# Splitting the next head's projection into pieces between the attention batches

## The chip, the cores and the metric

The kernel runs on all 8 cores of one Trainium2 chip, each core with its own half of one of four sequences: core 2b + half works on the 16 query blocks of 128 tokens of batch b whose index has that parity. Nothing is exchanged between the cores. The metric is the device time in microseconds of the slowest core, the median of several executions.

## What is computed

One block of a streaming encoder on x of shape (4, 4096, 1024): differential attention with 8 heads, a convolution branch, a gated merge of the two, and a feed-forward layer, each half closed by a layer norm. The part that matters here is the attention. Each head has two query and two key vectors of 64 per token, and a value of 128:

```python
q = apply_rope(q.reshape(B, S, N_HEADS, 2, HEAD_DIM), cos, sin)
k = apply_rope(k.reshape(B, S, N_HEADS, 2, HEAD_DIM), cos, sin)
...
    s = jnp.einsum('bhcqd,bhckd->bhcqk', qb, kb).astype(jnp.float32) * scale
    mask = k_chunk[None, :] <= q_chunk[:, None]
    s = jnp.where(mask, s, neg)
    p = jax.nn.softmax(s, axis=-1)
    a = p[:, :, 0] - lam * p[:, :, 1]
    outs.append(jnp.einsum('bhqk,bhkv->bhqv', a.astype(v.dtype), v[:, :, :kend]))
...
att = rms_norm(att, subln_g[l]) * (1.0 - lam_init)
...
mixed = jnp.einsum('bsd,de->bse', g_att * att + g_conv * conv, w_out[l])
```

Query block i (128 tokens) sees the keys of blocks 0 to i, with a mask by chunks of 64 tokens in the last one.

## The kernel before

The program is written instruction by instruction for each engine. A helper (`do`, `group`, `dma`) works out from the tiles read and written which semaphores the engine has to wait for, emits that wait, and emits the instruction. Each engine then executes its own list in the order in which the Python code emitted it. So the order of the Python calls is the order of the work; there is no planner.

The stages of the span are: the loads and the convolution branch (up to about 630 us), the projection of head 0 (up to 731 us), the eight heads of attention (up to about 2160 us), and the output projection with the feed-forward layer (to the end).

**A head of attention.** For head h the program runs through 16 query blocks j. Block j of a core sees 2j + 2 key blocks of 128 tokens. They are cut into batches: batches of kind "r" with up to 4 unmasked key blocks, and one last batch of kind "s" with the two key blocks that need a mask. So j = 0 has one batch, j = 1 and 2 have two, and j = 15 has nine. For each batch:

- `qk` (L646): TensorE multiplies keys and queries, 8 matmuls of 128 columns for a full batch, into one of two pairs of PSUM banks.
- `ex` (L662, or L669 to L673 with the mask): ScalarE takes the exponential out of PSUM into `PT`.
- `pvmm` (L682): TensorE multiplies with the values and sums over all batches of the block in banks 4 and 5.

In the loop over the batches (L755), `qk` of the next batch is emitted before `pvmm` of this one. After the last batch of a block, `normalize` (L687) copies the sums from banks 4 and 5 on ScalarE (L692) and runs six operations on VectorE (L693 to L701).

**The projection of the next head.** While head h attends, Q, K and V of head h + 1 are computed by `proj_block` (L575): one call per block of 128 tokens, 32 per head. Even token blocks need K and V only (256 columns), odd ones Q too (384 columns). A call holds 8 matmuls (L584) that sum over the 1024 inputs in PSUM bank 6, a copy of V (L587) and two products for the rotary embedding (L597, L599) on VectorE, two operations on GpSimd (L601, L603) that finish the rotation, and, put on a list for later, a closure `finish_block` that transposes K and Q on TensorE into bank 7 (L606, L608) and copies them out on VectorE (L610, L613). `flush_proj(1)` runs all closures of that list but the newest.

Two calls are made per query block j: `proj_block(h + 1, 2j)` in the first batch, after `pvmm`, and `proj_block(h + 1, 2j + 1)` in the last batch, after `normalize`. Each has a `flush_proj(1)` before it.

**The previous head.** From head 1 on, `att_transpose` (L714) also runs in the first batch of each block, ahead of the projection: it transposes a block of the previous head's result on TensorE into bank 7 (L715), and VectorE copies it out to `attT` (L717). At the end of a head, `flush_proj(0)` finishes the projection, `gates_merge` (L720) multiplies gates for the previous head on TensorE (L727) and merges, and `finalize_head` (L705) scales the head's result.

Head 0 has no `att_transpose`, and head 7 has no projection. Weights of the heads (`wqkv`, `wg`) are loaded by DMAs that GpSimd issues at the ends of heads.

Of the kernel before, what the change touches and what calls it, by code (L numbers as in the profile page):

```python
# [11 lines left out]
ALU = mybir.AluOpType  # L12
# [3 lines left out]
KC = 8  # L16
# [97 lines left out]
def build_program(stop_after=None, skip_b=False, max_j=NO):  # L114
# [33 lines left out]
    bankR = [Res() for _ in range(8)]  # L148
# [4 lines left out]
    ident_b = sb("ident_b", [128, 128], BF16)  # L153
# [12 lines left out]
    xT_bf = esX.enter_context(nc.sbuf_tensor("xT_bf", [128, KC, SEQ], BF16))  # L166
    cosT = esX.enter_context(nc.sbuf_tensor("cosT", [128, NB, 32], F32))
    sinT = esX.enter_context(nc.sbuf_tensor("sinT", [128, NB, 32], F32))

    xTR = Res()  # L170
    cmR = [[Res() for _ in range(4)] for _ in range(KC)]
    constR = Res()
# [33 lines left out]
    def sb0(name, shape, dtype):  # L206
# [8 lines left out]
    tabR = Res()  # L215
# [3 lines left out]
                                      in1=invf[:, :].unsqueeze(1).to_broadcast([128, NB, 32]), op=ALU.mult),  # L219
       reads=[constR], writes=[angR])  # L220

    def range_reduced_sin(dst):
# [27 lines left out]
       reads=[lamR, constR], writes=[lamR])  # L250
    do(DVE, lambda e: e.tensor_tensor(out=lamc[:, 4:5], in0=lamc[:, 2:3], in1=lamc[:, 3:4], op=ALU.subtract),
       reads=[lamR], writes=[lamR])
# [6 lines left out]
       reads=[constR], writes=[constR])  # L259
    do(DVE, lambda e: e.tensor_scalar(out=mb[:, :], in0=mb[:, :], scalar1=-30000.0, scalar2=None, op0=ALU.mult),  # L260
       reads=[constR], writes=[constR])
    do(DVE, lambda e: e.tensor_reduce(out=lamc[:, 6:7], in_=posbf[:, :], axis=AX.X, op=ALU.min),
       reads=[constR], writes=[lamR])
# [64 lines left out]
    for c in ([] if skip_b else range(KC)):  # L328
        dg = diag[c % 2]
        dgR = diagR[c % 2]  # L330
        for k in range(31):
            do(DVE, lambda e, k=k, c=c, dg=dg: e.tensor_scalar(
                out=dg[:, k, :], in0=ident_f[:, :], scalar1=pv[:, 64 + c * 31 + k:64 + c * 31 + k + 1], scalar2=None,
# [3 lines left out]
        for grp in range(5):  # L337
# [7 lines left out]
            else:  # L345
# [3 lines left out]
            wr = wglR[c // 4]  # L349
# [3 lines left out]
                  for k in range(KC)]  # L353
# [3 lines left out]
                                          start=(k == 0), stop=(k == KC - 1)) for k in range(KC)]  # L357
# [3 lines left out]
               reads=[bankR[2 + pa]], writes=[sgbR[pa]], extra=[t_pv])  # L361
# [4 lines left out]
            else:  # L366
# [5 lines left out]
               reads=[bankR[pa], sgbR[pa]], writes=[ubR], extra=[t_pv])  # L372
            if grp == 0:
                do(DVE, lambda e: e.tensor_tensor(out=ub[:, :, 0:32], in0=ub[:, :, 0:32],
                                                  in1=hv[:, :].unsqueeze(2).broadcast_to([128, NO, 32]), op=ALU.mult),
# [131 lines left out]
    wqkvR = [Res(), Res()]  # L507
# [63 lines left out]
    def flush_proj(keep):  # L571
        while len(proj_pending) > keep:
            proj_pending.pop(0)()

    def proj_block(h, tb):  # L575
        hb = h % 2
        w = wqkv[hb]
        own = (tb % 2 == 1)
        j = tb // 2
        c0 = 0 if own else 128  # L580
        pb = pcount[0] % NRB
        pcount[0] += 1
        pps = P8[:, 6, :]
        group(PE, [lambda e, k=k: e.matmul(pps[:, c0:384], xT_bf[:, k, tb * 128:(tb + 1) * 128], w[:, k, c0:384],  # L584
                                           start=(k == 0), stop=(k == KC - 1)) for k in range(KC)],
              reads=[xTR, wqkvR[hb]], writes=[bankR[6]])
        do(DVE, lambda e: e.tensor_copy(out=VX[hb][:, tb, 0:128], in_=pps[:, 256:384]),  # L587
           reads=[bankR[6]], writes=[VXR[hb][tb]])
        nco = 4 if own else 2
        cs = slice(0, 4) if own else slice(2, 4)  # L590
        T = pps[:, c0:256].rearrange("p (c t d) -> p c t d", c=nco, t=2)
        cosb = cosT[:, tb, :].unsqueeze(1).unsqueeze(1).to_broadcast([128, nco, 2, 32])
        sinb = sinT[:, tb, :].unsqueeze(1).unsqueeze(1).to_broadcast([128, nco, 2, 32])
        RA = ra[pb][:, :].rearrange("p (c t d) -> p c t d", c=4, t=2)
        RB = rb[pb][:, :].rearrange("p (c t d) -> p c t d", c=4, t=2)
        QK = qk_tm[pb][:, :].rearrange("p (c t d) -> p c t d", c=4, t=2)
        do(DVE, lambda e: e.tensor_tensor(out=RA[:, cs], in0=T, in1=cosb, op=ALU.mult),  # L597
           reads=[bankR[6], tabR], writes=[rabR[pb]])
        do(DVE, lambda e: e.tensor_tensor(out=RB[:, cs], in0=T, in1=sinb, op=ALU.mult),  # L599
           reads=[bankR[6], tabR], writes=[rabR[pb]])  # L600
        do(POOL, lambda e: e.tensor_tensor(out=QK[:, cs, 0, :], in0=RA[:, cs, 0, :], in1=RB[:, cs, 1, :], op=ALU.subtract),  # L601
           reads=[rabR[pb]], writes=[qkR[pb]])
        do(POOL, lambda e: e.tensor_tensor(out=QK[:, cs, 1, :], in0=RB[:, cs, 0, :], in1=RA[:, cs, 1, :], op=ALU.add),  # L603
           reads=[rabR[pb]], writes=[qkR[pb]])
        def finish_block():
            fns = [lambda e: e.transpose(misc_bf[:, 0:128], qk_tm[pb][:, 128:256], ident_b[:, :])]  # L606
            if own:
                fns.append(lambda e: e.transpose(misc_bf[:, 128:256], qk_tm[pb][:, 0:128], ident_b[:, :]))  # L608
            group(PE, fns, reads=[qkR[pb], constR], writes=[bankR[7]])
            do(DVE, lambda e: e.tensor_copy(out=KT[hb][:, tb * 128:(tb + 1) * 128], in_=misc_bf[:, 0:128]),  # L610
               reads=[bankR[7]], writes=[KTR[hb][tb]])
            if own:
                do(DVE, lambda e: e.tensor_copy(out=QT[hb][:, j * 128:(j + 1) * 128], in_=misc_bf[:, 128:256]),  # L613
                   reads=[bankR[7]], writes=[QTR[hb][j]])
        proj_pending.append(finish_block)

    class Batch:
        pass
# [131 lines left out]
    for h in range(NHEADS):  # L750
        if h + 2 < NHEADS:
            load_wqkv(h + 2)
        batches = make_batches(h)
        qk(batches[0])
        for i, b in enumerate(batches):  # L755
            ex(b)
            if i + 1 < len(batches):
                qk(batches[i + 1])
            pvmm(b)
            if b.first and h > 0:  # L760
                att_transpose(b.j)
            if b.first and h + 1 < NHEADS:
                flush_proj(1)
                proj_block(h + 1, 2 * b.j)
            if b.last:
                normalize(b)
                if h + 1 < NHEADS:
                    flush_proj(1)
                    proj_block(h + 1, 2 * b.j + 1)
        flush_proj(0)  # L770
        if h > 0:
            gates_merge(h - 1)
            load_wg(h)
        finalize_head()
# [263 lines left out]
```

How the kernel before makes its waits and increments, by code:

```python
    def wait(self, deps):  # L39
        for src, val in deps:
            if src is self and self.is_pe:
                continue
            if self.seen.get(src, 0) >= val:
                continue
            self.e.wait_ge(src.sem, val)
            self.seen[src] = val
# [1 line left out]
    def sig(self, ins):  # L48
        ins.then_inc(self.sem, 1)
        self.cnt += 1
        return (self, self.cnt)
# [52 lines left out]
def dma(queue, dq, out, in_, reads=(), writes=(), extra=()):  # L104
    queue.wait(_deps(reads, writes, extra))
    ins = queue.e.dma_start(out=out, in_=in_)
    ins.then_inc(dq.sem, 16)
    dq.cnt += 16
    t = (dq, dq.cnt)
    _upd(t, reads, writes)
    return t
```

## Time and profile before

| | |
|---|---|
| time of the runs | 2965.52, 2974.14 and 3099.78 us, median 2974.14 us |
| the profiled execution: time of the slowest core | 2959.67 us |
| its span, from the first to the last instruction (core 0) | 2958.5 us |
| spans of the eight cores | 2931.0 to 2958.5 us |
| granted TensorE clock, mean by core | 0.898 to 0.905 |
| TensorE busy (matmuls) | 2098.6 us, 71% |
| VectorE busy | 1047.2 us, 35% |
| ScalarE busy | 1063.6 us, 36% |
| GpSimd busy | 343.1 us, 12% |
| the chain that ended last, by engine | TensorE 49%, VectorE 15%, ScalarE 15%, DMA 10%, issue 10% |

The profile is that of the slowest core. Its engines are PE (TensorE matmuls), PEld (TensorE weight loads), DVE (VectorE), ACT (ScalarE), POOL (GpSimd) and SP. A granted clock of 1.00 is 2.4 GHz, 0.50 is 1.2 GHz. Matmuls overlap each other in the array, so a busy time of PE adds up their lengths where they do not, and the starts of successive groups say more than the lengths.

### The profile page before, as it was taken

To read this page: it belongs to the slowest core of one execution; us is meant where nothing else is said; L and a number is where in the kernel's file an instruction comes from. 1 tells how busy PE (TensorE), PEld (TensorE's weight loads), DVE (VectorE), ACT (ScalarE), POOL (GpSimd) and SP (SyncE) were. 2 spreads that over 40 slices of the span, in tenths; PEclk is the share of its full clock that TensorE was granted. 3 is DMA by queue.
4 is the path that set the end of the run, shared out by engine and by line. 5 is a ranking of instruction groups with operands and counts; after the bars stand their busy time and mean duration, and the time that the engine had idled before them with its cause. 6 is when DMAs were issued, how large, how long until landed. Compare 5 with 4: busy or idle time off the path is not lost.

```text
span 2958.5 us, 45644 instructions; the slowest of 8 cores (2931.0 to 2958.5 us)
## 1 busy us (share of the span) xinstructions
PE 2098.6 (71%) x16097; PEld 1124.4 (38%) x16160; DVE 1047.2 (35%) x3098; ACT 1063.6 (36%) x1467; POOL 343.1 (12%) x717
## 2 busy tenths in 40 slices
PE   0799996555776777777777777777635868878675
PEld 0344442223454544445444454445412323323232
DVE  3132323514424243342433425331223262443513
ACT  0111112420565645556465564657513112120210
POOL 1000003113112111111111111100000001000000
PEclk9999997879998989999898999986777989989788
DMA  9300001030001020010201000000084858667554
GB/s 135 56 1 1 1 1 29 1 29 7 6 2 12 2 19 2 3 17 2 19 2 14 6 2 8 2 8 1 8 154 60 128 111 122 109 125 118 100 86 85
DMA packets 125662, 117.68 MB, mean 40 GB/s; under 512 B 43904, under 2 KB 119168, under 8 KB 125312
## 3 DMA queue, kind: packets, MB, share of 16 engines
q0 software_dynamic: 119824, 95.43, 23.5%
q1 hardware_dynamic: 5616, 19.33, 1.9%
q8 instruction: 134, 2.20, 0.3%
q14 instruction: 88, 0.72, 0.1%
HBM read 201.78 MB, written 8.39 MB: 71 GB/s over the span
## 4 chain that ended last, share of the span: by engine, by line
PE 49%; DVE 15%; ACT 15%; DMA 10%; issue 10%; DVEq 1%; another core or an unknown queue 1%; POOL 1%; ACTq 0%; SPq 0%; POOLq 0%
PE P L381 8%; PE P L584 7%; DMA W<-w_ff 7%; PE P L938 6%; ACT PT L662 6%; PE P L682 5%; PE P L918 5%; PE P L727 4%; PE P L646 3%; PE P L355 2%; PE P L351 2%; DVE ra L597 2%; ACT PTd L669 2%; ACT PTd L671 2%; PE P L471 2%
## 5 line engine op out<-in xcount | busy, mean ns | idle before, releaser
L662 ACT ACTIVATE PT<-P,cst 128x1024 bf16<-128x1024 f32 (+1 forms) x512 | 529.2, 1058 | 250.2 <-PE P L646 247.0
L584 PE MATMUL P<-wqkv,xT_bf 128*128 128x256 bf16 (+1 forms) x2048 | 349.5, 317 | 74.5 <-DVE KT L610 42.8
L682 PE MATMUL P<-VX,PT 128*128 128x129 bf16 x3840 | 325.5, 228 | 96.8 <-ACT PT L662 91.2
L918 PE MATMUL P<-h1T,W 128*128 128x512 bf16 x1000 | 254.8, 417 | 91.6 <-ACT hr L923 43.5
L682 PEld LDWEIGHTS P<-VX,PT 128*128 128x128 bf16 x3840 | 240.0, 101 | 167.8 <-issue 149.2
L938 PE MATMUL P<-W,hidT 128*128 128x512 bf16 x1004 | 230.1, 388 | 37.1 <-DMA W<-w_ff 28.4
L584 PEld LDWEIGHTS P<-wqkv,xT_bf 128*128 128x128 bf16 x2048 | 194.0, 102 | 164.1 <-issue 106.3
L646 PE MATMUL P<-QT,KT 64*128 64x128 bf16 x4352 | 247.9, 227 | 4.2 <-ACT sC L732 4.2
L381 PE MATMUL P<-ubuf,diag 128*128 128x512 bf16 x992 | 229.3, 394 | 15.7 <-DVE ubuf L370 15.7
L693 DVE RECIPROCAL nst<-Oc 128x2 f32<-128x2 f32 x128 | 21.3, 166 | 568.2 <-ACT Oc L692 568.2
L601 POOL TENSOR_TENSOR qk_tm<-ra,rb 128x64 bf16<-128x64 f32 (+1 forms) x256 | 98.8, 386 | 976.7 <-DVE attT L717 558.3
L918 PEld LDWEIGHTS P<-h1T,W 128*128 128x128 bf16 x1024 | 105.7, 105 | 239.8 <-issue 143.4
L646 PEld LDWEIGHTS P<-QT,KT 64*128 64x128 bf16 x4352 | 133.2, 97 | 116.0 <-issue 75.8
L938 PEld LDWEIGHTS P<-W,hidT 128*128 128x128 bf16 x1024 | 100.8, 99 | 165.3 <-issue 51.3
L923 ACT ACTIVATE hr<-P,cst 128x512 f32<-128x512 f32 x128 | 87.6, 687 | 203.6 <-PE P L918 192.1
L925 DVE TENSOR_TENSOR hidT<-hr 128x512 bf16<-128x512 f32 x128 | 88.3, 692 | 203.5 <-ACT hr L923 203.5
L381 PEld LDWEIGHTS P<-ubuf,diag 128*128 128x128 bf16 x992 | 97.6, 99 | 147.4 <-issue 35.0
L587 DVE CAST VX<-P 128x128 bf16<-128x128 f32 x256 | 73.8, 288 | 188.2 <-PE P L584 143.6
L847 ACT ACTIVATE bmv<-bmv,cst 128x1 f32<-128x1 f32 x32 | 9.4, 294 | 360.3 <-DVE bmv L845 360.3
L606 PE MATMUL P<-ident_b,qk_tm 128*128 128x128 bf16 x256 | 57.0, 223 | 114.0 <-DVE attT L717 84.1
L682 PE MATMUL P<-VX,PTd 128*128 128x129 bf16 x512 | 54.6, 234 | 115.6 <-ACT PTd L673 115.4
L106 POOL DMA_DIRECT2D W<-w_ff x64 | 56.0, 877 | 694.6 <-PE P L918 409.4
(131 smaller groups left out, 2350.3 us busy)
## 6 DMA issues: line engine op xcount, KB each, us to landing
W<-w_ff POOLq DMA_DIRECT2D x64, 1024.0 KB, 9.3
xT_bf<-xT POOLq DMA_DIRECT2D x16, 512.0 KB, 31.8
xo<-xown SPq DMA_DIRECT2D x16, 512.0 KB, 5.8
y<-r SPq DMA_DIRECT2D x16, 512.0 KB, 2.6
wqkv<-w_in POOLq DMA_DIRECT2D x24, 256.0 KB, 10.6
wgl<-w_in POOLq DMA_DIRECT2D x4, 1024.0 KB, 26.5
wg<-w_in POOLq DMA_DIRECT2D x16, 256.0 KB, 7.6
wpw<-w_pw POOLq DMA_DIRECT2D x2, 1024.0 KB, 11.6
```

Of the source, the lines that this page charges most:

```text
L381: fc = [lambda e, k=k: e.matmul(y_ps.rearrange("p (b t) -> p b t", t=128), dg[:, k, :], ub[:, 4 * tg:4 * tg + 4, 2 + k:2 + k + 128], start ...
L584: group(PE, [lambda e, k=k: e.matmul(pps[:, c0:384], xT_bf[:, k, tb * 128:(tb + 1) * 128], w[:, k, c0:384], start=(k == 0), stop=(k == KC ...
L587: do(DVE, lambda e: e.tensor_copy(out=VX[hb][:, tb, 0:128], in_=pps[:, 256:384]), reads=[bankR[6]], writes=[VXR[hb][tb]])
L601: do(POOL, lambda e: e.tensor_tensor(out=QK[:, cs, 0, :], in0=RA[:, cs, 0, :], in1=RB[:, cs, 1, :], op=ALU.subtract), reads=[rabR[pb]], wr ...
L646: fns.append(lambda e, c=c, i=i, s_=s_: e.matmul(P8[:, 2 * b.buf + c, i * 128:(i + 1) * 128], KT[hb][64 * c:64 * c + 64, s_ * 128:(s_ + 1) ...
L662: do(ACT, lambda e: e.activation(out=pt[:, :, 0:n * 128], in_=stv[:, :, 0:n * 128], func=AF.Exp, bias=cst[:, 0:1], scale=0.125), reads=bk ...
L682: fns.append(lambda e, c=c, i=i, s_=s_: e.matmul(P8[:, 4 + c, 0:129], b.pt[:, c, i * 128:(i + 1) * 128], VX[hb][:, s_, 0:129], start=(b.fi ...
L727: group(PE, [lambda e, k=k: e.matmul(P8[:, bnk, :].rearrange("p (b t) -> p b t", t=128), wg[:, k, off:off + 128], rhs[k], start=(k == 0), ...
L918: group(PE, [lambda e, c=c: e.matmul(P8[:, hb_, :], W1[wi][:, c, fl * 128:(fl + 1) * 128], h1T[:, c, :], start=(c == 0), stop=(c == KC - 1 ...
L923: do(ACT, lambda e: e.activation(out=hr[f % 2][:, :], in_=P8[:, hb_, :], func=AF.Relu, bias=cst[:, 0:1], scale=1.0), reads=[bankR[hb_], co ...
L925: do(DVE, lambda e: e.tensor_tensor(out=hidT[:, f, :], in0=hr[f % 2][:, :], in1=hr[f % 2][:, :], op=ALU.mult), reads=[hrR[f % 2]], writes= ...
L938: fns.append(lambda e, tbl=tbl, fl=fl, f=f: e.matmul(P8[:, tbl, :], hidT[:, f, tbl * 128:(tbl + 1) * 128], W2[wi][:, fl, :], start=(g8 == ...
```

## The change

The body of `proj_block` becomes `proj_pieces`, which returns four functions in place of emitting everything. Each emits two of the eight matmuls. The first one makes the wait that stood before the group, the last one signals and emits the work on VectorE and GpSimd as before. The matmuls, their operands, the PSUM bank and the closures for the transposes stay what they were.

In the loop over the batches, the first batch of block j makes a list of ten steps for head h + 1: a flush, the four pieces of token block 2j, a flush, and the four pieces of token block 2j + 1. Every batch of block j, after its `pvmm`, takes an equal share of what is left, rounded up. With one batch it takes all ten; with two, five each; with three, 4, 3, 3; with five, two each; with nine, two in the first and one in each other. In the last batch the share is emitted before `normalize`, where the projection stood after it.

```diff
-    def proj_block(h, tb):
+    def proj_pieces(h, tb):
...
-        group(PE, [lambda e, k=k: e.matmul(pps[:, c0:384], xT_bf[:, k, tb * 128:(tb + 1) * 128], w[:, k, c0:384],
-                                           start=(k == 0), stop=(k == KC - 1)) for k in range(KC)],
-              reads=[xTR, wqkvR[hb]], writes=[bankR[6]])
-        do(DVE, lambda e: e.tensor_copy(out=VX[hb][:, tb, 0:128], in_=pps[:, 256:384]),
-           reads=[bankR[6]], writes=[VXR[hb][tb]])
...
+        rd, wr = [xTR, wqkvR[hb]], [bankR[6]]
+
+        def mm(e, k):
+            return e.matmul(pps[:, c0:384], xT_bf[:, k, tb * 128:(tb + 1) * 128], w[:, k, c0:384],
+                            start=(k == 0), stop=(k == KC - 1))
+
+        def piece0():
+            PE.wait(_deps(rd, wr, []))
+            mm(PE.e, 0)
+            mm(PE.e, 1)
...
+        def piece3():
+            mm(PE.e, 6)
+            t = PE.sig(mm(PE.e, 7))
+            _upd(t, rd, wr)
+            after_mm()
+
+        def after_mm():
+            do(DVE, lambda e: e.tensor_copy(out=VX[hb][:, tb, 0:128], in_=pps[:, 256:384]),
+               reads=[bankR[6]], writes=[VXR[hb][tb]])
...
+            proj_pending.append(finish_block)
+        return [piece0, piece1, piece2, piece3]
+
+    def proj_block(h, tb):
+        for p_ in proj_pieces(h, tb):
+            p_()
...
             if b.first and h + 1 < NHEADS:
-                flush_proj(1)
-                proj_block(h + 1, 2 * b.j)
+                qpieces = [lambda: flush_proj(1)] + proj_pieces(h + 1, 2 * b.j) + \
+                          [lambda: flush_proj(1)] + proj_pieces(h + 1, 2 * b.j + 1)
+                nb_left = 1 + (2 * b.j + 3) // 4
+            if h + 1 < NHEADS:
+                take = -(-len(qpieces) // nb_left)
+                nb_left -= 1
+                for _ in range(take):
+                    qpieces.pop(0)()
             if b.last:
                 normalize(b)
-                if h + 1 < NHEADS:
-                    flush_proj(1)
-                    proj_block(h + 1, 2 * b.j + 1)
```

The projection of head 0, ahead of the attention, still calls `proj_block` and emits the same instructions in the same order.

## Rows read from the trace of the kernel before

**Rows 1.** Busy us (instructions) in a stretch: heads 1 to 6; then clock, DMA share, GB/s
```profile
891.00:1972.00 1081.00, 790.24 (x8807) 501.82 (x8804) 422.79 (x1706) 610.11 (x834) 169.67 (x409) 0.95 0.08 8
```

**Rows 2.** Groups by line, whole span: busy us, mean ns, idle time before and its releasers
```profile
L606 PE MATMUL P<-ident_b,qk_tm 128*128 128x128 bf16 x256 | 57.0, 223 | 114.0 <-DVE attT L717 84.1 <-POOL qk_tm L603 15.6 <-DVE QT L613 12.2
```

**Rows 3.** Timeline inside a block of head 2: start us, length us, engine, line
```profile
1209.51 0.63 PE L682 MATMUL P<-VX,PT 128*128 128x129 bf16 x8 [0.46 <-ACT PT L662]
1210.07 0.41 PE L646 MATMUL P<-QT,KT 64*128 64x128 bf16 x8
1210.51 0.63 PE L682 MATMUL P<-VX,PT 128*128 128x129 bf16 x8
...
1210.65 2.12 ACT L662 ACTIVATE PT<-P,cst 128x1024 bf16<-128x1024 f32 x2 [0.29 <-PE P L646]
...
1211.91 0.63 PE L682 MATMUL P<-VX,PT 128*128 128x129 bf16 x8 [0.43 <-ACT PT L662]
```

**Rows 4.** Timeline between two blocks with many batches, head 2
```profile
1202.39 0.39 PE L682 MATMUL P<-VX,PTd 128*128 128x129 bf16 x4 [1.02 <-ACT PTd L673]
1202.63 0.22 PE L606 MATMUL P<-ident_b,qk_tm 128*128 128x128 bf16 x1
...
1202.75 1.46 PE L584 MATMUL P<-wqkv,xT_bf 128*128 128x384 bf16 x8
...
1203.34 1.11 ACT L662 ACTIVATE PT<-P,cst 128x1024 bf16<-128x1024 f32 x1
1203.41 0.17 DVE L693 RECIPROCAL nst<-Oc 128x2 f32<-128x2 f32 x1 [7.74 <-ACT Oc L692]
...
1204.59 0.63 PE L682 MATMUL P<-VX,PT 128*128 128x129 bf16 x8
...
1205.02 0.22 DVE L610 COPY KT<-P 128x128 bf16<-128x128 bf16 x1
...
1205.29 0.28 DVE L587 CAST VX<-P 128x128 bf16<-128x128 f32 x1
...
1206.00 0.42 DVE L599 TENSOR_TENSOR rb<-P,sinT 128x256 f32<-128x256 f32 x1
1206.35 0.21 DVE L717 COPY attT<-P 128x128 bf16<-128x128 bf16 x1
...
1206.70 0.22 PE L606 MATMUL P<-ident_b,qk_tm 128*128 128x128 bf16 x1 [0.97 <-DVE attT L717]
1206.76 1.03 PE L584 MATMUL P<-wqkv,xT_bf 128*128 128x256 bf16 x8
...
1207.73 0.41 PE L646 MATMUL P<-QT,KT 64*128 64x128 bf16 x8
1207.90 0.29 DVE L587 CAST VX<-P 128x128 bf16<-128x128 f32 x1 [0.65 <-PE P L584]
...
1208.25 2.12 ACT L662 ACTIVATE PT<-P,cst 128x1024 bf16<-128x1024 f32 x2 [2.47 <-PE P L646]
```

**Rows 5.** Timeline between two blocks with two batches, head 1: TensorE
```profile
1092.47 1.46 PE L584 MATMUL P<-wqkv,xT_bf 128*128 128x384 bf16 x8 [0.35 <-DVE rb L599]
...
1095.93 0.22 PE L606 MATMUL P<-ident_b,qk_tm 128*128 128x128 bf16 x1 [0.97 <-DVE attT L717]
```

**Rows 6.** Timeline between two blocks with many batches, head 0
```profile
857.44 0.39 PE L682 MATMUL P<-VX,PTd 128*128 128x129 bf16 x4 [1.02 <-ACT PTd L673]
...
863.11 2.12 ACT L662 ACTIVATE PT<-P,cst 128x1024 bf16<-128x1024 f32 x2 [2.28 <-PE P L646]
```

**Rows 7.** Timeline at the end of head 2: TensorE
```profile
1230.20 0.39 PE L682 MATMUL P<-VX,PTd 128*128 128x129 bf16 x4 [1.40 <-ACT PTd L673]
...
1235.90 16.62 PE L727 MATMUL P<-xT_bf,wg 128*128 128x512 bf16 x64
```

**Rows 8.** Busy us in two stretches: projection of head 0; a part of head 7
```profile
664.00:708.00 44.00, 23.67 (x170) 15.27 (x171) 19.13 (x77) 0.00 (x0) 13.69 (x36) 1.00 0.00 1
1990.00:2010.00 20.00, 13.58 (x135) 8.91 (x133) 5.08 (x24) 12.98 (x21) 0.00 (x0) 0.50 0.01 2
```

More of the change, by code:

```diff
@@ L583, in proj_block @@
         pps = P8[:, 6, :]
-        group(PE, [lambda e, k=k: e.matmul(pps[:, c0:384], xT_bf[:, k, tb * 128:(tb + 1) * 128], w[:, k, c0:384],
-                                           start=(k == 0), stop=(k == KC - 1)) for k in range(KC)],
-              reads=[xTR, wqkvR[hb]], writes=[bankR[6]])
-        do(DVE, lambda e: e.tensor_copy(out=VX[hb][:, tb, 0:128], in_=pps[:, 256:384]),
-           reads=[bankR[6]], writes=[VXR[hb][tb]])
-        nco = 4 if own else 2
-        cs = slice(0, 4) if own else slice(2, 4)
@@ L591, in proj_block @@
[L591 to L614, printed above, removed]
@@ L615, in proj_block, with piece1, piece2 @@
-        proj_pending.append(finish_block)
+        rd, wr = [xTR, wqkvR[hb]], [bankR[6]]
[6 more added lines that the diff above has]
+            mm(PE.e, 1)
+        def piece1():
+            mm(PE.e, 2)
+            mm(PE.e, 3)
+        def piece2():
+            mm(PE.e, 4)
+            mm(PE.e, 5)
@@ new lines, in piece3, with finish_block @@
+        def piece3():
[6 more added lines that the diff above has]
+               reads=[bankR[6]], writes=[VXR[hb][tb]])
+            nco = 4 if own else 2
+            cs = slice(0, 4) if own else slice(2, 4)
+            T = pps[:, c0:256].rearrange("p (c t d) -> p c t d", c=nco, t=2)
+            cosb = cosT[:, tb, :].unsqueeze(1).unsqueeze(1).to_broadcast([128, nco, 2, 32])
+            sinb = sinT[:, tb, :].unsqueeze(1).unsqueeze(1).to_broadcast([128, nco, 2, 32])
+            RA = ra[pb][:, :].rearrange("p (c t d) -> p c t d", c=4, t=2)
+            RB = rb[pb][:, :].rearrange("p (c t d) -> p c t d", c=4, t=2)
+            QK = qk_tm[pb][:, :].rearrange("p (c t d) -> p c t d", c=4, t=2)
+            do(DVE, lambda e: e.tensor_tensor(out=RA[:, cs], in0=T, in1=cosb, op=ALU.mult),
+               reads=[bankR[6], tabR], writes=[rabR[pb]])
+            do(DVE, lambda e: e.tensor_tensor(out=RB[:, cs], in0=T, in1=sinb, op=ALU.mult),
+               reads=[bankR[6], tabR], writes=[rabR[pb]])
+            do(POOL, lambda e: e.tensor_tensor(out=QK[:, cs, 0, :], in0=RA[:, cs, 0, :], in1=RB[:, cs, 1, :], op=ALU.subtract),
+               reads=[rabR[pb]], writes=[qkR[pb]])
+            do(POOL, lambda e: e.tensor_tensor(out=QK[:, cs, 1, :], in0=RB[:, cs, 0, :], in1=RA[:, cs, 1, :], op=ALU.add),
+               reads=[rabR[pb]], writes=[qkR[pb]])
+            def finish_block():
+                fns = [lambda e: e.transpose(misc_bf[:, 0:128], qk_tm[pb][:, 128:256], ident_b[:, :])]
+                if own:
+                    fns.append(lambda e: e.transpose(misc_bf[:, 128:256], qk_tm[pb][:, 0:128], ident_b[:, :]))
+                group(PE, fns, reads=[qkR[pb], constR], writes=[bankR[7]])
+                do(DVE, lambda e: e.tensor_copy(out=KT[hb][:, tb * 128:(tb + 1) * 128], in_=misc_bf[:, 0:128]),
+                   reads=[bankR[7]], writes=[KTR[hb][tb]])
+                if own:
+                    do(DVE, lambda e: e.tensor_copy(out=QT[hb][:, j * 128:(j + 1) * 128], in_=misc_bf[:, 128:256]),
+                       reads=[bankR[7]], writes=[QTR[hb][j]])
+            proj_pending.append(finish_block)
```

## The prediction, before the change was run

> **What bounds the kernel now.** Read first the busy time by stage [rows 1]. In heads 1 to 6, 1081 us of the span, TensorE is busy 790 us and ScalarE 610 us, with the clock at 0.95. Nobody is full, so the time sits in waits between the two. The groups by line then name one: the transposes of L606 leave TensorE idle 114.0 us, 84.1 of it behind the copy into `attT` [rows 2]. The rest is read from the timeline, in two places.
>
> *Inside a block j* the work is a loop of two batches [rows 3]. P·V issues at 1209.51; QK follows at 1210.07; the exponential on it starts at 1210.65, where ScalarE had been idle 0.29 us; two exponentials take 2.12 us; P·V of the second next batch issues at 1211.91, after 0.43 us of idle TensorE. So two batches take 2.40 us, and the loop is a chain: exponential, P·V, QK, exponential. TensorE has some 0.2 us free per batch, ScalarE 0.14.
>
> *Between block j and j+1* the chain breaks [rows 4]. I count from the issue of the last P·V of a block with many batches (1202.39 = 0). The projection of 384 columns starts at 0.36 and lasts 1.46; beside it VectorE starts the six operations of `normalize` (1.02), then copies KT (2.63), and does V and RoPE (last product at 3.61) and the `attT` copy (3.96). TensorE's transpose gets through at 4.31, the projection of 256 columns follows, QK issues at 5.34 and the third exponential starts at 5.86, after ScalarE was idle 2.47 us. That idle time, once per block, is what the change can reach.
>
> **The change, part by part.** The projection's instructions stay the same in number and size, on every engine; no DMA is moved, POOL keeps its own order (the RoPE pairs and, between heads, the weight loads), and SP has nothing here. What moves is TensorE's order, and with it VectorE's: `normalize` is now emitted after the pieces of the last batch. VectorE therefore holds its six operations behind V and RoPE of the last block, which wait for TensorE's last piece; behind `normalize` waits the `attT` copy, and behind that the transpose on TensorE, since both use bank 7.
>
> *Large j (9 and up: one piece falls to the last batch, transposes and one piece to the first), heads 1 to 6.* A piece is a quarter of a block: 1.46/4 = 0.37, or 1.03/4 = 0.26 us. The steps, all from [rows 4]: the last piece runs from 0.24 to 0.61; V follows 0.17 after it, as 1207.90 follows 1207.73 (0.78); the last RoPE product 0.71 after that (1205.29 to 1206.00), so 1.49; `normalize` starts 0.35 later, as the copy does there (1.84), and takes the 1.61 us between 1203.41 and 1205.02, so the `attT` copy starts at 3.45; the transpose 0.35 later at 3.80; piece, QK, and 0.52 from QK to exponential (1207.73 to 1208.25) give 3.86, 4.12, 4.64. The next P·V still waits for its own exponential and issues at 2.20 as now. So the third exponential starts 5.86 - 4.64 = 1.22 us earlier. The wait of [rows 2] does not go away: now `normalize`, not the projection's evictions, is late.
>
> The other pieces are paid for inside: three of 0.26, three of 0.37, and the pair of transposes (0.12, 1202.63 being 0.24 after the P·V, to 1202.75): 2.0 us. TensorE waits 1.02 us before the last P·V of every block for the masked exponentials (the first row of [rows 4]), which hides the two pieces ahead of it (0.74). Of the remaining 1.26, in a loop of two batches, the piece behind the first P·V delays that loop's QK by its length, while the other lies in TensorE's 0.43 us of idle time [rows 3]: half is paid, 0.63. Bounds: nothing (the idle time takes all) and the full 2.0. I take the half, since the chain of [rows 3] has room for one piece per loop. Net: -1.22 + 0.63, about -0.5 to -0.6; taken as -0.5.
>
> *Small j (0 to 2: one or two batches).* Here the last batch takes the whole 384-column block, as now, and only `normalize` moves. Now the transpose comes 3.46 us after the block's start [rows 5]. After, by the same steps: block 1.46, V 1.63, last product 2.34, `normalize` 2.69 to 4.30, copy, transpose at 4.65: +1.2 us at each of three boundaries.
>
> *In between (j 3 to 8).* Two or three pieces fall to the last batch; the values lie between these ends, and I take the middle, +0.3, for each of six.
>
> *End of a head.* Now the gates' first matmul starts 5.70 us after the last P·V [rows 7]. After: `normalize` from 1.84 to 3.45, the KT copy there, the second pair of transposes 0.35 later at 3.80, and the gates at 3.96: -1.7 us.
>
> Sum of a head from 1 to 6: 3 x 1.2 + 6 x 0.3 - 6 x 0.5 - 1.7 = +0.7 us; six heads +4.
>
> *Head 0* has no `att_transpose`, so there TensorE does not wait for `normalize`. Now its third exponential starts 863.11 - 857.44 = 5.67 us after the last P·V [rows 6]; after, the transpose goes right behind the P·V (2.20 + 0.56), piece, QK, exponential: 3.60. That is -2.07 + 0.63 = -1.4 at six boundaries, half of it (-0.7) at the six in between, nothing at the three small ones, and the head's end -1.7: -14 us. Head 7 projects nothing and stays.
>
> *The clock.* Taking a dense burst apart could cost clock. In the projection ahead of head 0, with TensorE busy 23.67 of 44 us in bursts with gaps of over 1 us, the granted clock is 1.00 (2.4 GHz); in head 7, without projection, it is 0.50 (1.2 GHz) for 20 us although TensorE is busy 13.58 of them [rows 8]. The matmuls of the projection, even in pieces, are what heads 0 to 6 have and head 7 lacks, so I cost the clock at nothing. The Trainium skill ("TensorE: Matmul & The Clock Gate", section "HAM oscillation — how this bites in real kernels") speaks against this change: it advises to run all K tiles of a tile in one go, because short bursts with waits between let the clock fall back each time. By that rule the time would be that of the second rival; the first stretch of [rows 8], bursts with waits at full clock, does not bear it out here.
>
> Sum: +4 - 14 = -10 us against the profiled execution, 2959.67 to 2950 us. That execution lies 14 us (0.5%) below the median of the runs, 2974.14, from which the same sum gives 2964. I forecast the middle, 2957 us.
>
> **Rivals.** *First, faster:* all seven heads go like head 0, because the `attT` copy is not held up. -14 x 7 = -98 in all: 2862 us. For it: six boundaries per head hold 2.47 us of idle ScalarE, and most of 1081 us lies in heads 1 to 6. Against it: VectorE works in the order written, as every row of [rows 4] shows (KT, V and RoPE all stand behind `normalize`, though their inputs were there). Pieces hidden wholly are a smaller form: -0.63 at six boundaries and half at six, seven heads, another -40: 2910 us.
>
> *Second, slower:* the clock falls. The stalls ahead of the transposes grow at small j, and no burst is longer than a piece at large j. TensorE is busy 790 of 1081 us in heads 1 to 6 [rows 1]; at half the clock that work would fill 1.46 of the stretch, so whatever share of it runs at 1.2 GHz becomes 46% longer. A quarter of it: 0.25 x 1081 x 0.46 = +124, 3074 us. It decides from a share of some 14% (69 us: 59 for 2% and the 10 of the gain). For it stands head 7 [rows 8], against it the projection ahead of head 0.
>
> *Third, slower:* each piece lies on the path at full length, 2.0 in place of 0.63. +1.37 at six boundaries and half at six, seven heads: +86, 3036 us. For it: the loop has no slack in its chain [rows 3]. Against it: two loops are interleaved, and TensorE's 0.43 us idle would have to stay empty.
>
> **How the numbers follow.** The forecast has 0.73, the first rival with its smaller form 0.13, the second 0.07, the third 0.07. A measurement of this kernel can tell about 2% (59 us) from no change. Faster by over that is the first rival's (0.13), slower the two others' (0.14), within it the forecast (0.73). The range goes down to 2900 (the smaller form of the first rival, from the lower basis) and up to 3015, halfway into the third.
>
> **What would show it.** Right: in heads 1 to 6 the interval between blocks about 1 us longer for the first blocks and 0.5 shorter for the last, head 0 shorter by some 14 us; the idle time before the transpose behind `att_transpose` still put down to the `attT` copy, with `normalize` ahead of it on VectorE; the loop of two batches at about 2.65 to 2.75 us where pieces lie in it. Wrong: the interval at small j unchanged (VectorE's order did not matter), the loop still 2.40 (pieces hidden) or near 3 (paid in full), or a granted clock in heads 1 to 6 far from 0.95.

## The result and the profile after

The changed kernel takes **3103.43 us** (median of 10 runs, 3090.12 to 3167.99) against 2971.80 us of the kernel before: 1.046 times as long, with an interval of 1.043 to 1.048. The profiled execution is 3103.27 us (span 3102.1 us, core 5), 143.6 us above that of the kernel before. The ratios here leave out runs in which the cores of one die were slowed by a lower clock, so 1.046 is not the quotient of the two medians.

The busy time by stage says where to look. The columns are those of [rows 1]; the stretches are head 0 and heads 1 to 6, from the first `normalize` to the last.

```profile
742.50:871.82 129.32, 104.12 (x1353) 68.19 (x1353) 54.09 (x226) 90.46 (x122) 23.29 (x60) 1.00 0.01 2
885.78:2104.07 1218.29, 896.66 (x8728) 550.07 (x8728) 437.33 (x1666) 605.34 (x822) 166.25 (x402) 0.81 0.06 6
```

ScalarE and GpSimd do what they did in [rows 1]. TensorE's matmuls are nearly as many (8728 records against 8807, in stretches that are not cut quite alike), but their busy time went from 790 to 897 us, and the granted clock from 0.95 to **0.81**. In head 0, whose projection is split in the same way, it is 1.00.

The groups by line (columns of [rows 2]) name the wait that grew:

```profile
L629 PE MATMUL P<-ident_b,qk_tm 128*128 128x128 bf16 x256 | 64.4, 251 | 177.3 <-DVE attT L745 150.0
```

84.1 us behind the `attT` copy have become 150.0. The timeline between two blocks with many batches of head 2 (columns of [rows 4], the same kind of boundary) shows it beside a second wait:

```profile
1225.52 0.39 PE L710 MATMUL P<-VX,PTd 128*128 128x129 bf16 x4
1225.75 0.49 PE L587 MATMUL P<-wqkv,xT_bf 128*128 128x384 bf16 x2
1226.17 0.41 PE L674 MATMUL P<-QT,KT 64*128 64x128 bf16 x8
...
1227.07 0.42 DVE L622 TENSOR_TENSOR rb<-P,sinT 128x256 f32<-128x256 f32 x1
1227.41 0.15 DVE L721 RECIPROCAL nst<-Oc 128x2 f32<-128x2 f32 x1
1227.72 0.63 PE L710 MATMUL P<-VX,PT 128*128 128x129 bf16 x8 [1.14 <-ACT PT L690]
1228.18 0.22 PE L743 MATMUL P<-ident_b,att 128*128 128x128 bf16 x1
1228.34 0.56 DVE L726 SCALAR_TENSOR_TENSOR A<-Oc,nst,dd 128x128 f32<-128x128 f32 x1
1229.22 0.22 DVE L745 COPY attT<-P 128x128 bf16<-128x128 bf16 x1
1229.59 0.22 PE L629 MATMUL P<-ident_b,qk_tm 128*128 128x128 bf16 x1 [1.19 <-DVE attT L745]
...
1230.48 1.11 ACT L690 ACTIVATE PT<-P,cst 128x1024 bf16<-128x1024 f32 x1 [1.90 <-PE P L674]
```

Here TensorE waits twice within 4 us. The **first wait** is 1.14 us for the next block's exponential: in [rows 4] the 1.46 us of the projection, behind the same P·V, filled that place. The **second wait** is 1.19 us behind the `attT` copy (0.97 in [rows 4]): that copy stands behind `normalize`, and `normalize` (from 1227.41) now behind the RoPE product. At the small j it grows to 2.70 and 2.83 us (0.97 in [rows 5]). Counted from the last P·V, the third exponential comes at 4.96, against 5.86 in [rows 4]. So the path across this boundary did become shorter, as predicted.

What can follow a boundary is shown by the next one (last P·V at 1238.58). Its first wait is again 1.14 us, its second one 0.99:

```profile
1242.66 0.26 PE L629 MATMUL P<-ident_b,qk_tm 128*128 128x128 bf16 x1 [0.99 <-DVE attT L745]
```

Cut into windows of 1.7 us, with the same columns as in the table of stages above:

```profile
1238.00:1239.70 1.70, 1.06 (x14) 0.60 (x14) 0.29 (x2) 0.92 (x3) 0.00 (x0) 1.00 0.00 0
1239.70:1241.40 1.70, 0.62 (x9) 0.65 (x9) 1.29 (x5) 1.70 (x2) 0.49 (x2) 0.91 0.00 0
1241.40:1243.10 1.70, 0.71 (x6) 0.24 (x3) 1.07 (x5) 0.24 (x1) 0.41 (x1) 0.50 0.00 0
1243.10:1244.80 1.70, 1.70 (x19) 1.33 (x18) 0.15 (x1) 0.79 (x1) 0.00 (x0) 0.50 0.04 10
1244.80:1246.50 1.70, 1.70 (x16) 0.97 (x15) 0.00 (x0) 0.37 (x2) 0.00 (x0) 0.50 0.00 0
1246.50:1248.20 1.70, 1.70 (x20) 1.18 (x18) 0.40 (x2) 1.07 (x1) 0.00 (x0) 0.58 0.00 0
1248.20:1249.90 1.70, 1.29 (x24) 1.04 (x23) 0.73 (x4) 1.57 (x2) 0.64 (x2) 1.00 0.00 0
```

In the two windows of the waits TensorE is busy 0.62 and 0.71 us. The granted clock falls at the end of the first of them (0.91), so ahead of the second wait, and is then at 0.50 (1.2 GHz) for some 7 us. In the last 5 of these TensorE is busy all of the time: the engine that had slack is now the bound. The interval between the `normalize` of this block and that of the next is 15.17 us, against 13.30 before.

The boundary shown first, with waits as long, is crossed at full clock, and the interval behind it is 13.06 us. In each of the heads 1 to 6 the clock holds in the intervals behind blocks 8 and 12 and falls in the other thirteen. So the waits do not bring it down every time.

### The profile page after: what moved, and what is told of

Same layout as the page of the kernel before. It is cut to its first block, busy times and chain, and to the rows that moved or that the text cites. A ratio compares the mean times of both kernels' runs of the same rounds, so it can differ in the third digit from the quotient of the medians.

```text
span 3102.1 us, 45707 instructions; the slowest of 8 cores (3080.3 to 3102.1 us)
## 1 busy us (share of the span) xinstructions
PE 2231.7 (72%) x16160; PEld 1179.0 (38%) x16160; DVE 1077.2 (35%) x3098; ACT 1068.0 (34%) x1467; POOL 343.4 (11%) x717
## 4 chain that ended last, share of the span: by engine, by line
PE 56%; DVE 14%; DMA 10%; issue 9%; ACT 9%; DVEq 1%; POOL 1%; ACTq 0%; POOLq 0%; SPq 0%
PE P L587 12%; PE P L710 8%; PE P L381 7%; DMA W<-w_ff 6%; PE P L969 6%; PE P L949 5%; PE P L674 5%; PE P L755 4%; ACT PT L690 4%; PE P L355 2%; DVE ra L620 2%; PE P L351 2%; DVE A L726 2%; PE P L471 2%; PE P L918 2%
## 5 line engine op out<-in xcount | busy, mean ns | idle before, releaser
L587 PE MATMUL P<-wqkv,xT_bf 128*128 128x256 bf16 (+1 forms) x2048 | 484.6, 367 | 77.9 <-DVE KT L633 49.8
L710 PE MATMUL P<-VX,PT 128*128 128x129 bf16 x3840 | 367.5, 247 | 122.3 <-ACT PT L690 118.0
L710 PEld LDWEIGHTS P<-VX,PT 128*128 128x128 bf16 x3840 | 269.3, 110 | 199.3 <-issue 184.2
L587 PEld LDWEIGHTS P<-wqkv,xT_bf 128*128 128x128 bf16 x2048 | 211.5, 117 | 166.9 <-issue 129.7
L674 PE MATMUL P<-QT,KT 64*128 64x128 bf16 x4352 | 270.6, 243 | 4.2 <-ACT sC L760 4.2
L674 PEld LDWEIGHTS P<-QT,KT 64*128 64x128 bf16 x4352 | 144.9, 103 | 187.1 <-issue 176.9
L629 PE MATMUL P<-ident_b,qk_tm 128*128 128x128 bf16 x256 | 64.4, 251 | 177.3 <-DVE attT L745 150.0
L755 PE MATMUL P<-xT_bf,wg 128*128 128x512 bf16 x512 | 128.9, 419 | 0.0
L370 DVE SCALAR_TENSOR_TENSOR ubuf<-P,pv,sgb 128x512 bf16<-128x512 f32 x40 | 30.0, 751 | 249.1 <-ACT sgb L360 249.1
```

Source lines behind the costliest of these rows:

```text
L587: return e.matmul(pps[:, c0:384], xT_bf[:, k, tb * 128:(tb + 1) * 128], w[:, k, c0:384], start=(k == 0), stop=(k == KC - 1))
L674: fns.append(lambda e, c=c, i=i, s_=s_: e.matmul(P8[:, 2 * b.buf + c, i * 128:(i + 1) * 128], KT[hb][64 * c:64 * c + 64, s_ * 128:(s_ + 1) ...
L710: fns.append(lambda e, c=c, i=i, s_=s_: e.matmul(P8[:, 4 + c, 0:129], b.pt[:, c, i * 128:(i + 1) * 128], VX[hb][:, s_, 0:129], start=(b.fi ...
L755: group(PE, [lambda e, k=k: e.matmul(P8[:, bnk, :].rearrange("p (b t) -> p b t", t=128), wg[:, k, off:off + 128], rhs[k], start=(k == 0), ...
```

## The experiments

Two theories run through the expectations. A: TensorE's idle time at the block boundaries takes the clock down. B: the split itself does, since no burst of matmuls is longer than a piece. What a third (C) says stands in the expectation that names it. In the table the two waits are those of TensorE at a boundary between blocks with many batches (e3 waits elsewhere, see there); "head 2" is the time from its first `normalize` to its last; the clock is that of a window over heads 1 to 6 with their ends, as above. A wait ahead of the last P·V for the masked exponentials, up to 1.1 us depending on the block (1.02 in [rows 4]), comes in all of these kernels and is not in the table.

| kernel | split in heads 1 to 6 | first wait, us | behind `attT`, us | clock | head 2, us | time to before |
|---|---|---|---|---|---|---|
| before | no | none | 0.97 | 0.95 | 151.1 | 1 |
| after | yes | 1.14 | 1.19 | 0.81 | 176.5 | 1.046 |
| e1 | yes | 1.14 | 1.16 | 0.85 | 167.1 | 3049, 3047 us to 2958 |
| e4 | no | none | 2.28 | 0.87 | 175.0 | 1.053 |
| e8 | yes | 0.49 | 1.83 | 0.86 | 168.6 | 1.029 |
| e2 | yes | 1.14 | none | 0.92 | 139.6 | 0.974 |
| e5 | yes | 1.14 | none, or 0.49 | 0.96 | 154.5 | 1.012 |
| e7 | yes | 0.27 | 1.19 | 0.96 | 155.5 | 1.011 |
| e3 | no | none | none | 0.96 | 149.2 | 0.994 |
| e6 | yes | 0.44 | none | 0.96 | 126.4 | 0.946 |

**e1: `normalize` ahead of the last batch's share**, as it stood before; the split stays.

```diff
+            if b.last:
+                normalize(b)
             if h + 1 < NHEADS:
                 take = -(-len(qpieces) // nb_left)
...
-            if b.last:
-                normalize(b)
```

> The changed kernel, with normalize emitted ahead of the batch's share of pieces, as it stood before the change; the splitting stays. Theory A (the clock falls because TensorE now stands still twice in close succession between two blocks: 1.1 us for the exponential that the projection used to cover, then 1 to 2.4 us behind the attT copy, which normalize holds up): blocks 0 to 2 are then in the old order and run as before (about 5.7 us apart at full clock), blocks up to 8 mostly too; blocks 9 to 15 keep both waits, and the clock keeps falling there. Mean clock in heads 1 to 6 about 0.92, time about 2990 us (2960 to 3030). Theory B (short pieces in place of one dense burst cost the clock, wherever normalize stands): nothing changes against the changed kernel, 3090 to 3110 us. Theory C (the place of normalize is all): time of before or less, 2950 us, clock 0.95 throughout.

3048.95 us in the profiled execution and 3046.68 in another run, against 2956.67 to 2964.21 us of the kernel before on that chip; two runs give no interval. Somewhat over a third of the loss came back. That is less than A's number had it (2960 to 3030 us), and more than B's. The intervals between the middle blocks of head 2 are near those of before again (9.26 and 8.28 us from block 4 to 6, 8.16 and 8.49 before, 9.90 after), but at the end they are those of after (13.04, 15.20, 15.41 us; after 13.06, 15.17, 15.40). There both waits are still present:

```profile
1228.89 0.63 PE L710 MATMUL P<-VX,PT 128*128 128x129 bf16 x8 [1.14 <-ACT PT L690]
1229.36 0.22 PE L743 MATMUL P<-ident_b,att 128*128 128x128 bf16 x1
1230.74 0.22 PE L629 MATMUL P<-ident_b,qk_tm 128*128 128x128 bf16 x1 [1.16 <-DVE attT L745]
```

The first interval of head 2, which A expected as before, is 10.51 us at a clock of 0.50 throughout (6.82 us before). Head 0 adds to the loss. In after it has the first wait alone and a clock of 1.00; in e1 a wait of 1.03 us behind the KT copy has joined it, and the clock there is 0.88. `normalize` alone, put back in its place, does not bring the time back, so C does not hold. Between A and B this run does not decide: the time lies outside both ranges.

**e4: the other half alone.** The kernel before, nothing split; only `normalize` goes behind the last block's projection.

```diff
             if b.last:
-                normalize(b)
                 if h + 1 < NHEADS:
                     flush_proj(1)
                     proj_block(h + 1, 2 * b.j + 1)
+                normalize(b)
```

> The kernel before, not split, with normalize emitted behind the projection block of the last batch: the change's reordering of VectorE alone. Laid out as in the prediction, the transpose at the block boundary comes 4.95 us after the last P.V in place of 4.31, so 0.64 us more at 90 boundaries, +58 us at full clock. Theory A in its strict form (two waits in succession are needed; here the block covers the first): clock near 0.95 in heads 1 to 6, time about 3020 us. Theory A in its wide form (one long wait of 2 us is enough): the clock falls as in the changed kernel, 3060 to 3150 us. Theory B (splitting costs the clock): 0.95, at most 3020 us.

3103.68 us in the profiled execution, ratio 1.0525 (1.0485 to 1.0564). Its boundary, and heads 1 to 6:

```profile
1184.90 0.39 PE L682 MATMUL P<-VX,PTd 128*128 128x129 bf16 x4 [1.06 <-ACT PTd L673]
...
1185.26 1.46 PE L584 MATMUL P<-wqkv,xT_bf 128*128 128x384 bf16 x8
...
1190.07 0.22 PE L606 MATMUL P<-ident_b,qk_tm 128*128 128x128 bf16 x1 [2.28 <-DVE attT L717]
```

```profile
891.06:2107.20 1216.14, 847.17 (x8728) 542.55 (x8728) 441.72 (x1666) 606.85 (x822) 165.92 (x402) 0.87 0.05 6
```

No matmul is split, and the clock falls to 0.87 all the same: A in its wide form, and the split is not needed for a fall of the clock. The transpose comes at 5.17, 0.86 later than in [rows 4], so part of the loss is path. An estimate from these rows: 0.86 us at 90 boundaries are 77 us, of the 152 that heads 1 to 6 lost (1061.9 us, each from first to last `normalize`, against 909.6).

**e5: work put into the second wait.** The changed kernel with ten matmuls of 256 columns behind each `att_transpose` of heads 1 to 6, whose result nothing uses.

```diff
                 att_transpose(b.j)
+                if h + 1 < NHEADS:
+                    for _ in range(10):
+                        PE.e.matmul(P8[:, 2 * b.buf, 0:256], ident_b[:, :], xT_bf[:, 0, 0:256], start=True, stop=True)
```

> The changed kernel, with ten matmuls of 256 columns added behind each att_transpose of heads 1 to 6; they write into a score bank that is free at that moment and nobody reads them. Work is only added, and every order and wait stays; TensorE is just not idle for about 1.1 us of the wait behind the attT copy. Theory A: the clock holds, 0.93 or more in heads 1 to 6, and the time falls to what the prediction laid out, 2950 to 2990 us, in spite of 15 x 6 x 1.1 us more matmul work. Theory B: clock and time as in the changed kernel or slower, 3100 us or more.

2988.57 us in the profiled execution, ratio 1.0120 (1.0081 to 1.0158): over 100 us faster than after, with more to compute.

```profile
1187.52 0.63 PE L710 MATMUL P<-VX,PT 128*128 128x129 bf16 x8 [1.14 <-ACT PT L690]
1187.98 0.22 PE L743 MATMUL P<-ident_b,att 128*128 128x128 bf16 x1
1188.04 1.25 PE L792 MATMUL P<-xT_bf,ident_b 128*128 128x256 bf16 x10
1189.79 0.22 PE L629 MATMUL P<-ident_b,qk_tm 128*128 128x128 bf16 x1 [0.49 <-DVE attT L745]
...
1197.61 0.39 PE L710 MATMUL P<-VX,PTd 128*128 128x129 bf16 x4
...
1200.33 1.25 PE L792 MATMUL P<-xT_bf,ident_b 128*128 128x256 bf16 x10
1201.69 0.22 PE L629 MATMUL P<-ident_b,qk_tm 128*128 128x128 bf16 x1
```

```profile
897.03:1992.60 1095.57, 859.03 (x9673) 558.79 (x9671) 436.69 (x1667) 605.20 (x822) 166.50 (x402) 0.96 0.06 7
```

At the first boundary shown 0.49 us of the wait is left, as at three others of the 36 behind blocks 9 to 14; at the next one nothing is left. There the transpose comes 4.08 us after the last P·V, no earlier than in after (4.07), and the pieces are as short as they were. Only the idle time is gone, and the clock is back at 0.96, as A had it. Against B alone this run would be weak, since the ten matmuls are themselves a burst longer than a piece. But in head 0 of after the projection is split in the same way, no matmul is added, and the clock is 1.00; so B does not hold.

**e7: work put into the first wait.** Eight such matmuls after `normalize` of the last batch instead, so that the second wait stays whole.

```diff
                 normalize(b)
+                if 0 < h < NHEADS - 1 and i + 1 < len(batches):
+                    for _ in range(8):
+                        PE.e.matmul(P8[:, 2 * b.buf, 0:256], ident_b[:, :], xT_bf[:, 0, 0:256], start=True, stop=True)
```

> The changed kernel, with eight matmuls of 256 columns (0.85 us at full clock) added behind the last batch's share in heads 1 to 6, so in the wait for the next exponential, ahead of the wait behind the attT copy, which stays. They write into a score bank that is free there and nobody reads them. If both waits together bring the clock down: at blocks 9 to 15, where the two are of like length, the clock holds and the intervals fall to 11 to 14 us (from 13.0 to 15.4); at blocks 0 to 4, where the projection block covers the first wait anyway and the second is 2.4 us, nothing is gained and some 0.8 us are lost (9 to 11 us). In sum about 3060 us (3020 to 3110). If only the second wait counts: as the changed kernel or slower throughout, 3100 us or more.

2983.91 us in the profiled execution, ratio 1.0114 (1.0016 to 1.0211).

```profile
1197.92 0.39 PE L710 MATMUL P<-VX,PTd 128*128 128x129 bf16 x4 [0.74 <-ACT PTd L701]
...
1198.47 1.04 PE L803 MATMUL P<-xT_bf,ident_b 128*128 128x256 bf16 x8
1200.12 0.63 PE L710 MATMUL P<-VX,PT 128*128 128x129 bf16 x8 [0.27 <-ACT PT L690]
...
1200.70 0.45 POOL L626 TENSOR_TENSOR qk_tm<-rb,ra 128x128 bf16<-128x128 f32 x1
1200.75 0.56 DVE L726 SCALAR_TENSOR_TENSOR A<-Oc,nst,dd 128x128 f32<-128x128 f32 x1
...
1202.00 0.22 PE L629 MATMUL P<-ident_b,qk_tm 128*128 128x128 bf16 x1 [1.19 <-DVE attT L745]
...
1202.89 1.11 ACT L690 ACTIVATE PT<-P,cst 128x1024 bf16<-128x1024 f32 x1 [1.81 <-PE P L674]
```

The transpose stands at 4.08 and the third exponential at 4.97, as in after (4.07, 4.96), and the 1.19 us are still there; the clock is 0.96. So this kernel is after with the same path and the clock restored, which lets the two parts of the loss be told apart below. It came out faster than expected (3020 to 3110 us): at small j the clock mostly holds too.

**e2: the second wait taken away.** `att_transpose` goes into the list of steps, ahead of the last piece, in heads 1 to 6.

```diff
-            if b.first and h > 0:
+            if b.first and h > 0 and h + 1 == NHEADS:
                 att_transpose(b.j)
...
+                if h > 0:
+                    qpieces.insert(9, lambda j=b.j: att_transpose(j))
```

> The changed kernel, with att_transpose taken from the head of a block's first batch and put into the list of pieces, ahead of the last piece, so that no transpose of the projection has to wait for the attT copy; splitting and the place of normalize stay. Theory A: the second of the two waits is gone in heads 1 to 6, which then run like head 0 of the changed kernel (129 us from the first to the last block, clock 1.00 between blocks): clock in heads 1 to 6 about 0.95 and time 2959 - 7 x 18 = about 2835 us (2820 to 2880). Theory B (pieces cost the clock): only the waits themselves go, some 1.3 us at 90 block boundaries, and the clock stays near 0.83 between blocks: about 2980 us (2950 to 3010).

2885.18 us in the profiled execution, ratio 0.9736 (0.9704 to 0.9769). The split kernel is now faster than before. It is some 50 us slower than the 2835 us expected, just outside the range (to 2880): the clock is 0.92, with drops left at a few boundaries, while the first wait of 1.14 us is unchanged.

```profile
1151.56 0.39 PE L710 MATMUL P<-VX,PTd 128*128 128x129 bf16 x4 [0.80 <-ACT PTd L701]
...
1153.76 0.63 PE L710 MATMUL P<-VX,PT 128*128 128x129 bf16 x8 [1.14 <-ACT PT L690]
1154.23 0.22 PE L629 MATMUL P<-ident_b,qk_tm 128*128 128x128 bf16 x1
```

**e3: the same without the split.** The kernel before with `att_transpose` behind the first projection block.

```diff
-            if b.first and h > 0:
-                att_transpose(b.j)
             if b.first and h + 1 < NHEADS:
                 flush_proj(1)
                 proj_block(h + 1, 2 * b.j)
+            if b.first and h > 0:
+                att_transpose(b.j)
```

> The kernel before, not split, with att_transpose put behind the first projection block of a query block in place of ahead of it. The transpose of L606 then no longer waits for the attT copy; but the projection block behind it still waits for the eviction of the last block out of bank 6, as in head 0 of the kernel before, whose blocks are only 0.2 us closer. So the move alone should give 0.2 x 15 x 6 = some 18 us: 2940 us (2925 to 2960), clock 0.97 as before. If the wait behind the attT copy is worth its whole 84 us by itself, 2880 us, and the gain of the kernel with att_transpose in the list would not need the splitting.

2952.42 us in the profiled execution, ratio 0.9939 (0.9914 to 0.9964), as expected. Freeing the transposes is worth little by itself: the block of 256 columns then waits 0.84 us for the KT copy at such a boundary. What e2 gains is gained by the split together with it.

**e6: both waits treated.** e2, and in blocks of three batches and more the last batch takes the last three pieces with the transpose of the previous head, the one before it two steps.

```diff
                 nb_left = 1 + (2 * b.j + 3) // 4
+                nb_all = nb_left
+                n_last = len(qpieces) - 7
             if h + 1 < NHEADS:
-                take = -(-len(qpieces) // nb_left)
+                if nb_all < 3 or nb_left == 1:
+                    take = -(-len(qpieces) // nb_left)
+                elif nb_left == 2:
+                    take = 2
+                else:
+                    take = -(-(len(qpieces) - n_last - 2) // (nb_left - 2))
```

> The kernel with att_transpose in the list, with another share of the pieces in blocks of three and more batches: the last batch takes the last three pieces (1.1 us of matmuls, as long as TensorE waits there for the next exponential), the batch before it one, and the first block's pieces are spread over the others. Theory A (TensorE's waits between two blocks drop the clock): the wait of 1.14 us before the next block's first P.V is filled, the remaining dips at blocks 9, 13 and 14 go, and two pieces per block leave the loops where they are half paid: about 0.3 to 1 us less per block, 2840 to 2870 us, against 2877 to 2885 for the kernel it is made from. If the wait for the exponential has no part in the dips: 2875 to 2890 us with the same intervals at blocks 9, 13 and 14.

**2799.44 us**, ratio 0.946 (0.940 to 0.951): the fastest version, by more than expected.

```profile
1100.91 0.39 PE L710 MATMUL P<-VX,PTd 128*128 128x129 bf16 x4
1101.14 0.81 PE L587 MATMUL P<-wqkv,xT_bf 128*128 128x384 bf16 x4
...
1103.11 0.63 PE L710 MATMUL P<-VX,PT 128*128 128x129 bf16 x8 [0.44 <-ACT PT L690]
1103.58 0.22 PE L629 MATMUL P<-ident_b,qk_tm 128*128 128x128 bf16 x1
1104.57 2.30 ACT L690 ACTIVATE PT<-P,cst 128x1024 bf16<-128x1024 f32 x2 [0.60 <-PE P L674]
```

```profile
882.30:1800.80 918.50, 751.15 (x8728) 469.06 (x8728) 436.32 (x1666) 603.61 (x822) 166.24 (x402) 0.96 0.07 8
```

The third exponential comes at 3.66, after 0.60 us of idle ScalarE (2.47 in [rows 4]).

**e8: the shares of e6, but `att_transpose` where the change has it.**

```diff
-                take = -(-len(qpieces) // nb_left)
+                if nb_all < 3 or nb_left == 1:
+                    take = -(-len(qpieces) // nb_left)
+                elif nb_left == 2:
+                    take = 2
+                else:
+                    take = -(-(len(qpieces) - 5) // (nb_left - 2))
```

> The changed kernel with the other share of the pieces alone (in blocks of three and more batches the last batch takes three pieces, the one before it one and a flush); att_transpose stays at the head of the first batch. The first of the two waits between blocks is then filled with the block's own work, as the added matmuls filled it; but the last piece ends 0.7 us later, so V, RoPE, normalize and the attT copy do too, and the second wait grows to about 1.9 us. If the idle time of the two together counts: 0.3 + 1.9 us lies close to the changed kernel's 1.1 + 1.2 us, the clock falls at many blocks, and the time is near 3050 us (2990 to 3110). If filling the first wait is what counts: clock 0.97 or more in heads 1 to 6 and about 2940 us (2910 to 2980).

3042.57 us in the profiled execution, ratio 1.0294 (1.0182 to 1.0406), clock 0.86. Pieces moved into the first wait shorten it to 0.49 us, but they delay `normalize`, and the second wait takes up what the first gave:

```profile
1217.88 0.63 PE L710 MATMUL P<-VX,PT 128*128 128x129 bf16 x8 [0.49 <-ACT PT L690]
1218.34 0.22 PE L743 MATMUL P<-ident_b,att 128*128 128x128 bf16 x1
1220.40 0.22 PE L629 MATMUL P<-ident_b,qk_tm 128*128 128x128 bf16 x1 [1.83 <-DVE attT L745]
```

The time is what was expected where the idle time of both counts. The two waits add up to 2.32 us, against 2.33 in after, but the clock is 0.86 and not 0.81: the sum alone does not decide. That the second wait grows is the difference from e7, where the work added to the first wait depends on nothing and holds up nothing.

## Why the prediction was wrong

The forecast was 2957 us; the second rival, which had 0.07, is what happened: the clock fell, and far from 0.95, one of the prediction's own signs of being wrong. Of the rival's two reasons the stalls were at work, at large j too, and the short bursts were not. **The step that failed** is the one on the clock: "The matmuls of the projection, even in pieces, are what heads 0 to 6 have and head 7 lacks, so I cost the clock at nothing". It asked whether the work was there, not whether TensorE would stand idle where it used to lie. Both waits could have been read from the prediction's own steps: it had the next P·V at 2.20 "as now" with one piece ahead of it in place of 1.46 us of projection, and the transpose at 3.80. The clock cost is measured by e7: heads 1 to 6, each from first to last `normalize`, take 1060.3 us in after and 933.4 in e7, at clocks of 0.81 to 0.82 and 0.99 to 1.00. So the term costed at nothing is **+127 us**; if e7's extra matmuls lengthen its path, the clock's part is larger by as much.

The rival's price was good. The share of heads 1 to 6 at 1.2 GHz is (1 - 0.81)/0.5 = 0.38, against 0.10 before; 0.28 more, by its formula, is 0.28 x 1081 x 0.46 = 139 us, a rough figure, since 0.38 is a share of a longer stretch. Only its chance was far too low. The advice that the prediction set aside (the Trainium skill, "TensorE: Matmul & The Clock Gate", section "HAM oscillation — how this bites in real kernels") was about short bursts with waits between them. The runs agree with its second half: splitting alone keeps the clock (head 0 of after at 1.00, e6 at 0.96), and waits alone lose it (e4 at 0.87). Closer to this case is the same page's section "A second HAM failure mode: psum-queue depth-cycling", by which short idle times between groups of matmuls make the clock swing between its two levels; the waits of 1.14 and 1.19 us and the windows at 1.00 and 0.50 above are that picture.

The other steps, measured where the clock is nearly whole:

- *Small j*, +1.2 us at three boundaries. In head 2 of e7 the first three intervals are 8.40, 7.37 and 8.28 us, before 6.82, 5.69 and 7.64: +3.9 in place of +3.6. Right, as far as this shows: in the first of them both kernels run for 3 to 4 us at 1.2 GHz. In after itself the second is 9.53: the clock again.
- *Middle*, +0.3 at six: +1.6 in place of +1.8. Right.
- *Large j*, -0.5 at six, -3.0 in all: -1.05, and some 0.6 of that is a fall of the clock in head 2 of the kernel before (12.30 and 12.50 us there, 12.11 in head 3). So the sign was right and the size was not. The third exponential comes at 4.96, not 4.64, mostly since `normalize` takes 1.81 us and not 1.61; 0.32 at six boundaries is most of the difference. The interior estimate held: in the loop of e7, two batches take 2.52 to 2.85 us (predicted 2.65 to 2.75, 2.40 before).
- *End of a head*, -1.7: the gates' first matmul comes 4.24 us after the last P·V in heads 1, 4 and 5 of after (4.58 in head 2), against 5.70 in [rows 7], so -1.5 (-1.1). Right.
- *Head 0*, -14 with its end: -18.3 from first to last `normalize`. At large j -8.4 against a predicted -8.4; in the middle -8.0 against -4.2; at small j -1.9 against nothing. At the last boundary the interval went from 14.32 to 12.87 us, the predicted -1.4. Most of it is `normalize`'s move: e4, without a split, has 135.9 us there, -11.8.

The 143.6 us are then: head 0 -18; the clock +127; longer path of heads 1 to 6 at nearly full clock +24 (933.4 less 909.6 before), the path of e7's extra matmuls included; and +11 for the rest. Of this, +9 lies between the last `normalize` of a head and the first of the next, where the prediction had only a gain; it was not followed further.

Shown by runs: most of the loss comes from TensorE's idle time at the boundaries by way of the clock, and either of the two waits, filled, gives it back. Still open: how much idle time, how placed, makes the clock fall, and whether the idle time itself counts or the work missing in it, since the added matmuls changed both. The kernel before stands still for 1.02 and 0.97 us at the boundary of [rows 4], with the projection of 1.46 us between, and keeps its clock; after crosses block 12 with 1.14 and 1.19 and keeps it too. A first wait of 1.14 us with no second one is mostly borne (e2, 0.92), but not at every boundary.

## What to carry to other kernels

When work is moved off a place where an engine would otherwise wait, ask what that engine does there afterwards; for TensorE the answer can cost more than the path saves, because the matmuls that follow run at half the clock. List its idle times near each boundary before and after, and look for heads or stages of the same kernel with such gaps. If a gap remains, take away what the wait is for (e2, e6) before filling it with idle matmuls (e5, e7), which only buys the clock back.

## What the hardware did that was not expected

The group of `normalize`'s fourth operation, before and in after:

```profile
L698 DVE SCALAR_TENSOR_TENSOR A<-Oc,nst,dd 128x128 f32<-128x128 f32 x128 | 45.0, 352 | 13.4
L726 DVE SCALAR_TENSOR_TENSOR A<-Oc,nst,dd 128x128 f32<-128x128 f32 x128 | 64.0, 500 | 13.7 <-DVE dd L724 0.5
```

Its mean went from 352 to 500 ns. It is the same instruction, but it now runs beside GpSimd's RoPE operations, as the two rows of e7 at 1200.70 and 1200.75 show: 0.56 us there, 0.35 before, with GpSimd idle. In e5, where GpSimd's operation at 1188.10 falls beside the third one, that one takes 0.56 (0.29 before) and the fourth 0.35. The Trainium skill ("SBUF — State Buffer", section "Who interferes with whom") says that VectorE and GpSimd share a pair of ports, and that an instruction of VectorE with two inputs in SBUF contends with one of GpSimd that reads SBUF; the rows of the fourth operation, which reads `Oc` and `dd`, agree. The third reads only `Oc` at that size, and is slower all the same; that sentence does not cover it. The difference in the fourth is the 0.2 us per block that the prediction's `normalize` lacked.
